# Weight products outside the feed-forwards and experts as plain fp32 matmuls, from longer landing rings

## The chip, the cores and the metric

The kernel runs on one core of one Trainium2 chip. The metric is the device time of one execution in microseconds, lower is better; the figure given is the median of the runs.

## The reference

The reference runs two networks one after the other on x of 512 tokens by 1024. The first has two layers of a diffusion-like block: adaLN modulation, a mixer (latent attention beside a convolution in the even layer, RWKV beside neighbourhood attention in the odd one), and an expert-choice mixture, with 256 context tokens beside the 512. The second has a forgetting attention, a sparse attention, and a convolutional feed-forward after each. All is float32. What the change touches are the products of activations with weights outside the feed-forwards and the experts:

```python
h = rms_norm(x, norm1_g[i]) * (1.0 + sc1) + sh1          # then h @ ev_w_in, or h @ od_w_in
...
x = x + g1 * y                                            # y ends in @ ev_w_out, or @ od_w_out
...
proj = xn @ w_in                                          # a_w_in (3 x 1024 + 16 columns), b_w_in (1024 + 48)
...
parts = (hn @ kv_w).reshape(B, T, 6, N_KV_GROUPS, HEAD_DIM)
```

Inside the latent attention stand two smaller ones, with mla_w_uq (384 to 768) and mla_w_ukv (256 to 1024). All the others have 1024 rows.

## The kernel before

The work is a row of stages. Each stage (`Stage`) has its own buffers, semaphores and a block in which every engine has its list of instructions, written out by hand; a stage ends when all engines are through. Two functions compute the weight products.

`linear` computes products of rows that lie transposed in SBUF. The weight is cut in pieces of 256 columns (PW). A "tok" job has tokens on the output's partitions: one unit is a tile of 128 tokens by up to 256 columns. A "feat" job has features there: one unit is 128 features by a range of 512 or 256 tokens. A unit is summed over K tiles of 128 rows in one of NB PSUM banks. It is used for mla_w_uq and mla_w_ukv, for the output products (`add_gated`, with ev_w_out and od_w_out), and for the second part of od_w_in (feat jobs over 512 + 256 tokens, 15 feature tiles).

`normed_linear` does the same after an RMS norm: ScalarE squares and takes the root, VectorE divides (`normed`), TensorE turns the tile (`turn_ps`, eight turns of 128 by 128), and gains and shifts are applied on the way from PSUM. It is used for ev_w_in, the first part of od_w_in, a_w_in, kv_w (with the compression of keys as a "guest" in the same stage) and b_w_in.

Both multiply float32 numbers by three fp32r products. Every weight piece is split: ScalarE copies it to an fp32r tile (`w_hi`, L798 and L590), VectorE subtracts this from the piece (`w_lo`, L873 and L608). The rows are split too (`h1T_hi`, `h1T_low`, `mixedT_hi`, `mixedT_lo`, L879, L903, L615). TensorE then sums, for each unit,

```python
for j, (x, v) in enumerate(((hh, wh), (hh, wl), (hl, wh))):
    for k in range(K):
```

In `normed_linear` a tile with a shift goes over a buffer `shifted` (L894). Pieces land in a ring of RING slots, 3 by default, 2 for ev_w_in, kv_w and the second part of od_w_in; SP issues the load of a slot again when the piece in it is split. The weights of the two output products and of the mla products are loaded a stage or more ahead (`Early`). In the odd layer the low parts of the rows are stored to DRAM after the first part of od_w_in and loaded again for the second (`low_from`).

Plain fp32 matmuls stand in other stages before the change too. L2992 (norms of RWKV's keys) has four groups by two ranges of 512 and 256 columns, each one matmul with the 128 by 128 `pair_ones` as its weights; L3062 has such products of 512 columns; the experts (L2044, L2056) are plain fp32 on 64 or 32 columns of the array.

`norm_turn` norms and turns the rows for the two mla products, while an adaLN modulation (`mod`, `ada_ring`) and taps of the convolution (`taps`, on VectorE) run beside it.

Of the kernel before, what the change touches and what calls it, by code (L numbers as in the profile page):

```python
# [7 lines left out]
F32 = mybir.dt.float32  # L8
# [6 lines left out]
P = 128  # L15
# [333 lines left out]
def norm_turn(nc, x, width, outT, segments, ident, keep=None, lowT=None, early=None, mod=None, chunks=(), first=False,  # L349
              taps=None):  # L350
# [10 lines left out]
    with Stage(nc) as st:  # L361
        junk = st.sb("squares", [P, width])
        xn = keep if keep is not None else st.sb("normed", [P, n, width])
# [12 lines left out]
        hi_ready = st.sem("hi_ready")  # L376
        low_ready = st.sem("low_ready")
        shifted = lowT is not None and segments[0][3] is not None
        part = st.sb("low_unshifted", [P, 4, 512]) if shifted else None
        units = [(first, count, gain, shift, k) for first, count, gain, shift in segments for k in range(K)]  # L380
        mod_ps = [st.ps(f"ada_ps{i}", [P, 512]) for i in range(4 if mod is not None else 0)]
        block = st.block()

        @block.sync
        def _(sp):
            if first:
                mod.load_first(sp)
            if early is not None:
                early.load_first(sp)
            if mod is not None:  # L390
                mod.sync(sp, chunks)
                mod.store(sp, chunks)

        @block.scalar
        def _(act):
# [8 lines left out]
            if mod is not None:  # L404
                mod.keep_partial(act, chunks[0], mod_ps)
            if lowT is not None:
                u = 0
                for first, count, gain, shift in segments:
                    for k in range(K):
                        act.wait_ge(turned, u + 1)  # L410
                        to, src = outT[:, k, first * P:(first + count) * P], ps[u % 4][:, 0:count * P]
                        if shift is None:
                            ins = nc.scalar.activation(to, src, ACT.Copy, scale=gain[:, k:k + 1])
                        else:
                            ins = nc.scalar.activation(to, src, ACT.Identity, scale=gain[:, k:k + 1],
                                                       bias=shift[:, k:k + 1])
                        ins.then_inc(hi_ready, 1)
                        u += 1
            if mod is not None:
                mod.keep_partial(act, chunks[1], mod_ps)  # L420
                mod.keep_total(act, chunks[0], mod_ps)
                mod.keep_total(act, chunks[1], mod_ps)

        @block.vector
        def _(dve):
            if taps is not None:
                taps.add(dve, 6)
# [8 lines left out]
            u = 0  # L436
            for first, count, gain, shift in segments:
                for k in range(K):
                    dve.wait_ge(turned, u + 1)
                    to = outT[:, k, first * P:(first + count) * P]  # L440
                    if lowT is not None:
                        dve.wait_ge(hi_ready, u + 1)
                        low = lowT[:, k, first * P:(first + count) * P]
                        if shifted:
                            if u >= 4:
                                dve.wait_ge(low_ready, u - 3)
                            low = part[:, u % 4, 0:count * P]
                        ins = nc.vector.scalar_tensor_tensor(
                            out=low, in0=ps[u % 4][:, 0:count * P],
                            scalar=gain[:, k:k + 1], in1=to.bitcast(F32), op0=ALU.mult, op1=ALU.subtract)  # L450
                    elif shift is None:
                        ins = nc.vector.tensor_scalar(to, ps[u % 4][:, 0:count * P], gain[:, k:k + 1], None, ALU.mult)
                    else:
                        ins = nc.vector.tensor_scalar(to, ps[u % 4][:, 0:count * P], gain[:, k:k + 1],
                                                      shift[:, k:k + 1], ALU.mult, ALU.add)
                    ins.then_inc(kept, 1)
                    u += 1
                    if taps is not None:
                        taps.add(dve, 2)
            if taps is not None:  # L460
                taps.add(dve, 10)
            if shifted:
                dve.wait_ge(low_ready, len(units))

        @block.gpsimd
        def _(pool):
            for u, (first, count, gain, shift, k) in enumerate(units if shifted else ()):
                pool.wait_ge(kept, u + 1)
                nc.gpsimd.tensor_scalar(lowT[:, k, first * P:(first + count) * P], part[:, u % 4, 0:count * P],
                                        shift[:, k:k + 1], None, ALU.add).then_inc(low_ready, 1)  # L470

        @block.tensor
        def _(pe):
            u = 0
            if mod is not None:
                mod.partial(pe, chunks[0], mod_ps)
# [3677 lines left out]
```

## Time and profile before

| what | value |
|---|---|
| median of 3 runs | 4164.89 us (4163.84 to 4169.29) |
| profiled execution, span | 4167.8 us (no time of its own is listed beside it) |
| TensorE matmul busy | 3632.9 us, 87% |
| TensorE weight load busy | 2565.1 us, 62% |
| VectorE busy | 1958.1 us, 47% |
| ScalarE busy | 1143.7 us, 27% |
| GpSimd busy | 648.3 us, 16% |
| mean granted TensorE clock | 0.941 |

The stages with weight products stand at about 46 to 194 us (ev_w_in), 240 to 285 (the mla products), 498 to 575 (ev_w_out), 1199 to 1321 and 1414 to 1552 (od_w_in, first and second part), 2070 to 2123 (od_w_out), 2672 to 2831 (a_w_in), 3389 to 3448 (kv_w) and 3463 to 3536 (b_w_in). Busy times of matmuls overlap at their ends, so a group's sum of durations is more than the time that it takes; the distance between starts tells that.

### The profile page before, as it was taken

What the parts mean: (1) busy time and instruction counts of PE and PEld (TensorE: products, weight loads), DVE (VectorE), ACT (ScalarE), POOL (GpSimd) and SP (SyncE); (2) the same over time, 40 slices, a digit from 0 to 9 for tenths busy, and PEclk for the clock granted to TensorE, in tenths of its full rate; (3) what the DMA queues carried; (4) which work ended last, traced back from release to release, by engine and by line L of the source; (5) the groups of instructions that cost most, each with busy time, mean ns of one, the idle gap of its engine ahead of it and who ended that gap; (6) DMA issues with size and microseconds to landing.
All of it is one profiled execution on the core that took longest, in us unless ns stands there. A gap on an engine that the chain in (4) does not pass through costs nothing. (4 is left out here: it accounts for less than half of the span.)

```text
span 4167.8 us, 71056 instructions
## 1 busy us (share of the span) xinstructions
PE 3632.9 (87%) x29972; PEld 2565.1 (62%) x29972; DVE 1958.1 (47%) x3688; ACT 1143.7 (27%) x2375; POOL 648.3 (16%) x687
## 2 busy tenths in 40 slices
PE   5978878999979897989769777798899997899999
PEld 4845663444448783858553222396788776677877
DVE  4688751001045556756640000255477445656762
ACT  2124510000023413434310000225432223663221
POOL 0014400111102301525200000014100001430000
PEclk8998888999989998989889999999999998999999
DMA  4142248999941213010269999810123221012322
GB/s 171 58 162 63 77 185 315 394 395 394 394 146 80 89 49 115 4 43 4 95 233 401 402 401 400 309 56 21 63 91 96 91 93 43 22 47 66 96 91 81
DMA packets 195492, 660.04 MB, mean 158 GB/s; under 512 B 27708, under 2 KB 86076, under 8 KB 145368
## 3 DMA queue, kind: packets, MB, share of 16 engines
q1 hardware_dynamic: 182392, 621.16, 39.7%
q0 software_dynamic: 12784, 34.35, 3.2%
q8 instruction: 238, 3.90, 0.4%
q14 instruction: 78, 0.64, 0.0%
HBM read 626.01 MB, written 29.44 MB: 157 GB/s over the span
## 5 line engine op out<-in xcount | busy, mean ns | idle before, releaser
L3488 DVE TENSOR_TENSOR ffn_w_lo<-ffn_landing,ffn_w_hi 128x1024 fp32r<-128x1024 f32 x128 | 156.9, 1226 | 295.7 <-ACT ffn_w_hi L3466 295.7
L3437 PE MATMUL ffn_ps<-ffn_inT_hi,ffn_w_hi 128*128 128x512 f32 x704 | 279.2, 397 | 3.5 <-PEq L70 3.5
L3437 PE MATMUL ffn_ps<-ffn_inT_lo,ffn_w_hi 128*128 128x512 f32 x704 | 278.1, 395 | 0.0
L3437 PE MATMUL ffn_ps<-ffn_inT_hi,ffn_w_lo 128*128 128x512 f32 x704 | 277.4, 394 | 0.0
L2044 PE MATMUL up_ps<-w_quarter,rowsT 128*64 128x512 f32 x1024 | 235.9, 602 | 38.5 <-DMA w_quarter<-in_moe_w 38.4
L2044 PE MATMUL down_ps<-w_quarter,hiddenT 128*64 128x512 f32 x1024 | 236.4, 601 | 32.3 <-DMA w_quarter<-in_moe_w 30.3
L2044 PE MATMUL gate_ps<-w_quarter,rowsT 128*64 128x512 f32 x1024 | 236.6, 608 | 27.6 <-DMA w_quarter<-in_moe_w 18.8
L1960 POOL DMA_INDIRECT summed_dram<-gains_then_rows,part_row x48 | 74.7, 1557 | 932.1 <-DVE gains_then_rows L2174 927.2
L2104 ACT ACTIVATE rowsT<-misc_ps 128x384 f32<-128x384 f32 (+1 forms) x64 | 27.9, 438 | 603.9 <-PE misc_ps L2033 602.3
L2167 DVE TENSOR_TENSOR gain_then_hidden<-up_ps,gain_then_hidden 128x768 f32<-128x768 f32 (+1 forms) x32 | 26.4, 825 | 352.2 <-PE up_ps L2056 181.3
L2044 PEld LDWEIGHTS down_ps<-w_quarter,hiddenT 128*64 128x64 f32 x1024 | 68.6, 136 | 190.5 <-issue 129.9
L3466 ACT ACTIVATE ffn_w_hi<-ffn_landing 128x1024 fp32r<-128x1024 f32 x128 | 134.9, 1054 | 183.3 <-PE ffn_ps L3450 165.5
L2044 PEld LDWEIGHTS up_ps<-w_quarter,rowsT 128*64 128x64 f32 x1024 | 67.8, 137 | 184.0 <-issue 109.3
L2044 PEld LDWEIGHTS gate_ps<-w_quarter,rowsT 128*64 128x64 f32 x1024 | 69.6, 139 | 174.8 <-issue 119.9
L2174 DVE SCALAR_TENSOR_TENSOR gains_then_rows<-down_ps,part_gates,row_gain 128x512 f32<-128x512 f32 (+1 forms) x48 | 30.3, 659 | 311.9 <-PE down_ps L2056 170.4
L1530 ACT ACTIVATE probT<-probT_ps 128x384 f32<-128x384 f32 (+3 forms) x336 | 145.9, 455 | 96.9 <-PE probT_ps L1485 95.4
L2160 DVE COPY hiddenT<-misc_ps 128x512 f32<-128x512 f32 (+1 forms) x48 | 27.4, 599 | 306.1 <-PE misc_ps L2074 306.1
L3437 PEld LDWEIGHTS ffn_ps<-ffn_inT_hi,ffn_w_hi 128*128 128x128 f32 x704 | 133.5, 190 | 34.5 <-issue 4.2
L3437 PEld LDWEIGHTS ffn_ps<-ffn_inT_hi,ffn_w_lo 128*128 128x128 f32 x704 | 133.4, 190 | 31.0
L3437 PEld LDWEIGHTS ffn_ps<-ffn_inT_lo,ffn_w_hi 128*128 128x128 f32 x704 | 133.6, 190 | 29.3
L1567 DVE TENSOR_REDUCE negmax<-score_ps 128x1 f32<-128x128 f32 (+4 forms) x240 | 131.0, 546 | 27.8 <-PE score_ps L1475 26.2
L2112 ACT ACTIVATE gain_then_hidden<-gate_ps 128x768 f32<-128x768 f32 (+1 forms) x32 | 22.6, 705 | 380.2 <-PE misc_ps L2074 360.0
(727 smaller groups left out, 8348.0 us busy)
## 6 DMA issues: line engine op xcount, KB each, us to landing
w_quarter<-in_moe_w SPq DMA_DIRECT2D x384, 1024.0 KB, 18.1
ffn_landing<-in_f_w_up SPq DMA_DIRECT2D x88, 512.0 KB, 3.5
ada_ring<-in_ada_w SPq DMA_DIRECT2D x80, 512.0 KB, 5.4
ffn_landing<-in_f_w_down SPq DMA_DIRECT2D x44, 512.0 KB, 3.5
w_landing<-in_od_w_in SPq DMA_DIRECT2D x13, 1024.0 KB, 6.1
w_landing<-in_a_w_in SPq DMA_DIRECT2D x12, 1024.0 KB, 5.0
ada_landing<-in_ada_w SPq DMA_DIRECT2D x8, 1024.0 KB, 12.5
w_landing<-in_ev_w_in SPq DMA_DIRECT2D x6, 1024.0 KB, 5.7
```

Source lines behind the costliest of these rows:

```text
L1530: nc.scalar.activation(pT[:, i % ST, a:b], pt[k % 2][:, 0:b - a], ACT.Copy).then_inc(tkept, 1)
L1567: nc.vector.reduce_max(mx[:, m:m + 1], score(i, 0, n), AX_X, negate=True).then_inc(maxed, 1)
L1960: nc.gpsimd.indirect_dma_start(out=to, out_offset=bass.IndirectOffsetOnAxis(ap=pidx[:, part, e:e + 1], axis=0), in_=ys[e % 2][:, cols], in ...
L2044: mm = nc.tensor.matmul(out[n * 64:(n + 1) * 64, 0:LW], v[:, k, 0:LR], land[c][:, kk, n * LW:(n + 1) * LW], start=(k == 0), stop=(k == KD ...
L2104: nc.scalar.activation(xs[:, half * HK:(half + 1) * HK, :], misc[half][:, 0:HK * R].rearrange("p (k r) -> p k r", k=HK), ACT.Copy).then_in ...
L2112: nc.scalar.activation(hid[:, 0:W], p1[:, 0:W], ACT.Silu).then_inc(silu_ready, 1)
L2160: nc.vector.tensor_copy(hT[:, :, r0:r0 + r].rearrange("p (n j) r -> p j n r", n=n), misc[part][:, 0:KD * r].rearrange("p (j n r) -> p j n ...
L2167: tt(hid[:, 0:W], p3[:, 0:W], hid[:, 0:W], ALU.mult).then_inc(hid_ready, 1)
L2174: last = nc.vector.scalar_tensor_tensor(out=ys[e % 2][:, cols], in0=py[:, cols], scalar=gall[:, part, e:e + 1], in1=g2r[:, cols], op0=ALU. ...
L3437: mm = nc.tensor.matmul(ps[c % 4][:, :], w[:, c % NP, cols], h[:, k, :], start=(k + i == 0), stop=(k == KD - 1 and i == 2))
L3466: nc.scalar.activation(wh[:, c % NP, :], land[:, c % NL, :], ACT.Copy).then_inc(hi_ready, 1)
L3488: nc.vector.tensor_tensor(wl[:, c % NP, :], land[:, c % NL, :], wh[:, c % NP, :].bitcast(F32), ALU.subtract).then_inc(split, 1)
```

## The change

All weight products in `linear`, `normed_linear` and what calls them take the float32 tiles as they are. Nothing is split; the tiles `w_hi`, `w_lo`, the low rows and the buffer `shifted` go, with their semaphores, and so do the store and reload of the low rows in the odd layer. TensorE waits for a piece's landing and SP for the units summed with the piece before in the slot. In `normed_linear` ScalarE now makes the left four of a tile's eight row blocks and VectorE the right four, both straight from PSUM to the float32 `h`. The rings are 6 long by default in `normed_linear` (3 before), 5 for ev_w_in (2), 3 for kv_w (2), 6 in the second part of od_w_in (2). `norm_turn` keeps its rows with ScalarE alone. The feed-forwards, the experts and the attentions' own products stay as they were.

```diff
@@ linear
-                    sp.wait_ge(split, c - RING + 1)
+                    sp.wait_ge(summed, before[c - RING + 1])
...
-            for k in range(len(low_landed)):
-                pool.dma_start(hl[:, k, :], low_from[:, k, :]).then_inc(low_landed[k], 16)
...
-                pe.wait_ge(split, c + 1)
+                pe.wait_ge(landed[c % RING], 16 * (c // RING + 1))
...
-                    for j, (x, v) in enumerate(((hh, wh), (hh, wl), (hl, wh))):
-                        for k in range(K):
...
+                    for k in range(K):
+                        if job[0] == "tok":
+                            t = unit[0]
+                            mm = nc.tensor.matmul(ps[u % NB][:, 0:b - a], h[:, k, t * P:(t + 1) * P],
+                                                  land[:, c % RING, k, 0:b - a], start=(k == 0), stop=(k == K - 1))
+                        else:
+                            f, (r0, r1) = unit
+                            mm = nc.tensor.matmul(ps[u % NB][:, 0:r1 - r0], land[:, c % RING, k, f * P - a:(f + 1) * P - a],
+                                                  h[:, k, r0:r1], start=(k == 0), stop=(k == K - 1))
...
-        @block.scalar
-        def _(act):
-            def hi_part(c):
...
-                    nc.scalar.activation(wh[:, c % RING, :, 0:b - a], land[:, c % RING, :, 0:b - a], ACT.Copy) \
-                        .then_inc(hi_ready, 1)
...
-            def lo_part(c):
...
-                    nc.vector.tensor_tensor(wl[:, c % RING, :, 0:b - a], land[:, c % RING, :, 0:b - a],
-                                            wh[:, c % RING, :, 0:b - a].bitcast(F32), ALU.subtract).then_inc(split, 1)
...
@@ normed_linear
-def normed_linear(nc, x, segments, h, w, jobs, ident, heads=(), RING=3, beside=(), early=None, arrived=None, guest=None,
-                  conv=None):
+def normed_linear(nc, x, segments, h, w, jobs, ident, heads=(), RING=6, beside=(), arrived=None, guest=None, conv=None):
...
-                        pe.wait_ge(rows_split if not shifted else moved, 2 * (i - 2) + half + 1)
+                        pe.wait_ge((left_rows, right_rows)[half], i - 1)
...
+            def left_half(i):
                 t = tiles[i]
                 gain, shift = column[t]
...
+                act.wait_ge(turned, 2 * i + 1)
+                for k in range(HK):
+                    to, src = h[:, k, t * P:(t + 1) * P], tp[i % 2 * 2][:, k, :]
+                    if shift is None:
+                        ins = nc.scalar.activation(to, src, ACT.Copy, scale=gain[:, k:k + 1])
+                    else:
+                        ins = nc.scalar.activation(to, src, ACT.Identity, scale=gain[:, k:k + 1], bias=shift[:, k:k + 1])
+                ins.then_inc(left_rows, 1)
...
+            def right_half(i):
                 t = tiles[i]
                 gain, shift = column[t]
...
+                dve.wait_ge(turned, 2 * i + 2)
+                for k in range(HK, KD):
+                    to, src = h[:, k, t * P:(t + 1) * P], tp[i % 2 * 2 + 1][:, k - HK, :]
+                    if shift is None:
+                        ins = nc.vector.tensor_scalar(to, src, gain[:, k:k + 1], None, ALU.mult)
+                    else:
+                        ins = nc.vector.tensor_scalar(to, src, gain[:, k:k + 1], shift[:, k:k + 1], ALU.mult, ALU.add)
+                ins.then_inc(right_rows, 1)
...
@@ the odd layer, second part of od_w_in
-                    ("feat", 1024, 512, rg, shifted(VF, 0, 8)), ("feat", 1536, 384, rg, shifted(T, 0, 12))], RING=2,
-                   low_from=low_dram, beside=odd_loads)
...
+                ("feat", 1024, 512, rg, shifted(VF, 0, 8)), ("feat", 1536, 384, rg, shifted(T, 0, 12))], RING=6,
+               beside=odd_loads)
```

On TensorE, the stage of ev_w_out (`lin_ps_14`; the two rows ahead of it are turns of the stage before) begins like this before the change, and goes on in the same way to its end:

```order
L1754 MATMUL columns_ps_13<-ident,normed 128x128 x24
L70 UNCONDITIONAL_BRANCH
L550 UNCONDITIONAL_BRANCH
L578 MATMUL lin_ps_14<-w_hi,mixedT_hi 128x256 x8
L578 MATMUL lin_ps_14<-w_lo,mixedT_hi 128x256 x8
L578 MATMUL lin_ps_14<-w_hi,mixedT_lo 128x256 x8
L578 MATMUL lin_ps_14<-w_hi,mixedT_hi 128x256 x8
L578 MATMUL lin_ps_14<-w_lo,mixedT_hi 128x256 x8
```

After the change the same stage reads, with what stands before and behind it:

```order
L1572 MATMUL columns_ps_13<-ident,normed 128x128 x24
L70 UNCONDITIONAL_BRANCH
L484 UNCONDITIONAL_BRANCH
L496 MATMUL lin_ps_14<-ev_w_out_landing,mixedT 128x256 x192
L70 UNCONDITIONAL_BRANCH
L1799 UNCONDITIONAL_BRANCH
L1823 MATMUL up_ps<-ident,normed_rows 128x128 x8
```

The 24 fp32r matmuls of a unit are now 8 plain ones, 192 in the stage's 24 units.

On VectorE, the head of the first part of od_w_in (stage 17), from its third norm on, was before the change:

```order
L863 RECIPROCAL inverse_root<-inverse_root 128x1
L866 TENSOR_SCALAR normed<-x,inverse_root 128x1024
L894 TENSOR_SCALAR shifted<-turn_ps_17,gm_1,modT 128x128 x8
L879 TENSOR_TENSOR h1T_low_1a<-shifted,h1T_hi 128x4x128
L873 TENSOR_TENSOR w_lo<-w_landing,w_hi 128x2048
L894 TENSOR_SCALAR shifted<-turn_ps_17,gm_1,modT 128x128 x4
L879 TENSOR_TENSOR h1T_low_1a<-shifted,h1T_hi 128x4x128
```

and after it (x8 are four blocks of the first tile and four of the second):

```order
L717 RECIPROCAL inverse_root<-inverse_root 128x1
L720 TENSOR_SCALAR normed<-x,inverse_root 128x1024
L732 TENSOR_SCALAR h1T<-turn_ps_17,gm_1,modT 128x128 x8
L717 RECIPROCAL inverse_root<-inverse_root 128x1
L720 TENSOR_SCALAR normed<-x,inverse_root 128x1024
L732 TENSOR_SCALAR h1T<-turn_ps_17,gm_1,modT 128x128 x4
```

The subtractions for the low rows and for w_lo are gone from VectorE's list, and half of a tile's blocks have moved to ScalarE.

## Rows read from the trace of the kernel before

**Rows 1.** The page, part 1: busy us (share of the span) xinstructions

```profile
PE 3632.9 (87%) x29972; PEld 2565.1 (62%) x29972; DVE 1958.1 (47%) x3688; ACT 1143.7 (27%) x2375; POOL 648.3 (16%) x687
```

**Rows 2.** By stretch: PE, PEld, DVE, ACT, POOL busy, PEclk, DMA, GB/s

```profile
62.40:193.50 131.10, 125.18 (x840) 115.81 (x840) 85.13 (x163) 23.49 (x26) 0.00 (x0) 0.97 0.12 37
498.00:575.00 77.00, 71.20 (x576) 71.03 (x576) 37.24 (x59) 13.12 (x10) 2.95 (x5) 0.94 0.15 49
1424.90:1552.40 127.50, 127.50 (x720) 112.38 (x720) 68.78 (x94) 12.60 (x7) 0.00 (x0) 0.98 0.21 68
2686.00:2831.00 145.00, 144.67 (x1184) 141.11 (x1184) 73.86 (x124) 36.06 (x50) 19.20 (x8) 0.98 0.21 67
2200.00:2670.00 470.00, 369.47 (x1622) 115.85 (x1618) 33.38 (x47) 19.72 (x43) 37.03 (x29) 0.99 1.00 394
```

**Rows 3.** Timeline at stage heads: start us, us, engine line op [idle <-releaser]

```profile
62.40 2.04 PE L771 MATMUL lin_ps<-w_hi,h1T 128*128 128x256 f32 x8 [6.10 <-DVE h1T_low L879]
...
498.18 1.91 ACT L590 ACTIVATE w_hi<-ev_w_out_landing 128x2048 fp32r<-128x2048 f32 x1 [0.34 <-PEq L70]
...
503.70 2.05 PE L578 MATMUL lin_ps<-w_hi,mixedT_hi 128*128 128x256 f32 x8 [7.42 <-DVE mixedT_lo L615]
...
1210.05 1.91 ACT L798 ACTIVATE w_hi<-w_landing 128x2048 fp32r<-128x2048 f32 x1 [0.94 <-DMA w_landing<-in_od_w_in]
...
1216.31 2.04 PE L771 MATMUL lin_ps<-w_hi,h1T_hi 128*128 128x256 f32 x8 [7.16 <-DVE h1T_low_1a L879]
...
1420.59 1.91 ACT L590 ACTIVATE w_hi<-w_landing 128x2048 fp32r<-128x2048 f32 x1 [8.50 <-DMA w_landing<-in_od_w_in]
...
1424.88 3.79 PE L578 MATMUL lin_ps<-h1T_hi,w_hi 128*128 128x512 f32 x8 [11.11 <-DVE w_lo L608]
...
1430.05 1.92 ACT L590 ACTIVATE w_hi<-w_landing 128x2048 fp32r<-128x2048 f32 x1 [7.54 <-DMA w_landing<-in_od_w_in]
...
2683.93 2.29 DVE L873 TENSOR_TENSOR w_lo<-w_landing,w_hi 128x2048 fp32r<-128x2048 f32 x1 [1.14 <-ACT w_hi L798]
...
2686.28 2.07 PE L771 MATMUL lin_ps<-w_hi,haT 128*128 128x256 f32 x8 [2.77 <-DVE w_lo L873]
...
3441.08 9.93 PE L3691 MATMUL turn_ps<-cmp_w,blocks 128*64 128x256 f32 x64 [3.15 <-DVE blocks L3653]
```

**Rows 4.** Timeline of PE alone, in a_w_in (2700) and od_w_in (1460)

```profile
2700.39 2.04 PE L771 MATMUL lin_ps<-w_hi,haT 128*128 128x256 f32 x16
...
2703.20 0.98 PE L771 MATMUL lin_ps<-w_hi,haT 128*128 128x256 f32 x7
...
1460.53 2.00 PE L578 MATMUL lin_ps<-h1T_hi,w_hi 128*128 128x512 f32 x8
...
1466.00 1.11 PE L578 MATMUL lin_ps<-h1T_hi,w_hi 128*128 128x256 f32 x8
...
1468.87 2.00 PE L578 MATMUL lin_ps<-h1T_hi,w_hi 128*128 128x512 f32 x8
```

**Rows 5.** Timeline: plain fp32 products on the full array, PE and PEld

```profile
1567.26 5.43 PE L2992 MATMUL norm_ps<-squares,pair_ones 128*128 128x512 f32 x16 [0.38 <-DVE squares L2977]
...
1568.22 0.62 PEld L2992 LDWEIGHTS norm_ps<-squares,pair_ones 128*128 128x128 f32 x3 [0.24 <-issue]
...
1569.51 0.62 PEld L2992 LDWEIGHTS norm_ps<-squares,pair_ones 128*128 128x128 f32 x3 [0.24 <-issue]
...
2050.78 3.60 PE L3062 MATMUL mean_ps<-lora_in,g 128*128 128x512 f32 x8
```

**Rows 6.** Timeline: VectorE's first rows, shifted (od_w_in) and not (a_w_in)

```profile
1205.80 2.64 DVE L894 TENSOR_SCALAR shifted<-turn_ps,gm,modT 128x128 f32<-128x128 f32 x8
...
2680.63 2.16 DVE L903 SCALAR_TENSOR_TENSOR haT<-turn_ps,a_norm,haT 128x128 fp32r<-128x128 f32 x8
```

**Rows 7.** Waits of PE in ev_w_in and in od_w_in: us in total, times, longest

```profile
PE lin_ps L771 <- DVE h1T_low L879: 12.0, 4, 6.1
...
PE lin_ps L771 <- DVE h1T_low_1a L879: 13.3, 4, 7.2
```

More of the change, by code:

```diff
@@ L375, in norm_turn @@
         kept = st.sem("kept")
[L376 to L381, printed above, removed]
+        mod_ps = [st.ps(f"ada_ps{i}", [P, 512]) for i in range(4)]
         block = st.block()
@@ L387, in _ @@
                 mod.load_first(sp)
[L388 to L392, printed above, removed]
+            early.load_first(sp)
+            mod.sync(sp, chunks)
+            mod.store(sp, chunks)
         @block.scalar
@@ L435, in _ @@
                     .then_inc(normed, 1)
[L436 to L470, printed above, removed]
+            taps.add(dve, 10 + 4 * K)
         @block.tensor
@@ L474, in _ @@
             u = 0
-            if mod is not None:
-                mod.partial(pe, chunks[0], mod_ps)
-            for first, count, gain, shift in segments:
+            mod.partial(pe, chunks[0], mod_ps)
+            for first, count, gain in segments:
                 pe.wait_ge(normed, first - t0 + count)
@@ L504, in linear @@
     pieces = [(job, a, min(a + PW, job[2])) for job in jobs for a in range(0, job[2], PW)]
-    whole_tiles = sorted({t for job in jobs for t in job[3]}) if whole is not None else []
     def units(piece):
@@ L669, in normed_linear @@
         xn = st.sb("normed", [P, 2, D])
-        shifted = any(shift is not None for _, shift in column.values())
-        part = st.sb("shifted", [P, 2, HK, P]) if shifted else None
         ss, rs, eps = st.sb("sum_squares", [P, nt]), st.sb("inverse_root", [P, nt]), st.sb("eps", [P, 1])
@@ L700, in _ @@
             for c, (job, a, b) in enumerate(pieces):
-                if early is not None and c < RING:
-                    continue
                 if c >= RING:
-                    sp.wait_ge(split, c - RING + 1)
+                    sp.wait_ge(summed, before[c - RING + 1])
                 sp.dma_start(land[:, c % RING, :, 0:b - a], wv[:, :, job[1] + a:job[1] + b]).then_inc(landed[c % RING], 16)
-                if guest is not None and c == RING - 1:
+                if guest is not None and c == min(RING, len(pieces)) - 1:
                     guest.load(sp)
@@ L2370, in keep @@
             return nc.vector.tensor_tensor(to, to, tmp[:, i, 0:b - a], ALU.add)
[L2372 to L2373 removed]
+        linear(nc, inT, K, w, [("tok", 0, D, tiles, keep)], beside=beside, then=then, early=early, residual=x_landed)
 def split_pieces(w):
```

337 lines of the change are left out of this document (91 added, 246 removed).

## The prediction

> **What bounds the kernel now.** I first read the page: TensorE is busy for 87% of the span, VectorE for 47%, ScalarE for 27% [rows 1]. So a change on VectorE and ScalarE counts only where TensorE waits for them, and a change in TensorE's own work counts nearly in full. Next comes the table by stretch [rows 2]. Its first four stretches are weight products alone (ev_w_in, ev_w_out, the second part of od_w_in, a_w_in), and in each TensorE is busy for 92 to 100% (71.20 of 77 us, 127.50 of 127.5) while VectorE stands at 48 to 65% and ScalarE at 10 to 25%. So these stages are TensorE's, and the splitting of weights (ScalarE's w_hi, VectorE's w_lo) runs beside them, except at their heads. The rows of the heads, in the order of time [rows 3], show it: TensorE sits idle until the first piece and the first rows are split.
>
> **The products: three fp32r become one fp32.** The stages hold these products (one k of 128 rows; the counts follow from the loops: pieces of 256 columns, times token tiles or feature tiles and token ranges, times k):
> ev_w_in 160 of 256 columns, 64 of 512, 48 of 160; mla_w_uq 54 and mla_w_ukv 48 of 256; ev_w_out 192 of 256; od_w_in first part 256 of 256; od_w_in second part 120 of 256 and 120 of 512; od_w_out 128 of 256; a_w_in 384 of 256 and 8 of 512; kv_w 64 and 16; b_w_in 128 and 8. Together 1534 of 256, 216 of 512, 48 of 160.
>
> Now: the duration of one matmul is no price, since they overlap; the starts are. 24 fp32r matmuls (8 products) take 2703.20 - 2700.39 = 2.81 us in a_w_in, and 2.87 us (1466.00 to 1468.87) in od_w_in, so 351 to 359 ns for three; I take 355. With 512 columns 24 take 1466.00 - 1460.53 = 5.47 us, 684 ns for three; I take 690, chosen a little above, since four rows of one unit are a short sample [rows 4]. For 160 columns no row is shown; three lie between three streams of 160 columns and the 351 ns of the 256 ones, and I take 315.
>
> After: a plain fp32 product. This kernel has eight on the full 128 by 128 array, at L2992, alternately of 512 and of 256 columns, with a weight load each. The trace shows x16 matmul records for the 8, so a product is two records, with two weight loads. The pattern of weight loads of 1568.22 us comes again at 1569.51: 1.29 us for one product of 512 and one of 256 columns [rows 5]. That is 768 columns, 1.68 ns a column: 859 ns for 512, 430 ns for 256, and 269 ns for 160. That the rate holds in long runs is seen at L3062, where eight records of 512 columns take 3.60 us with the tail of the last. One record by itself should last about 0.6 us (an estimate), which leaves 3.0 / 7 = 0.43 us a record, 0.86 a product [rows 5].
>
> So each product of 256 columns costs 75 ns more, of 512 columns 169 ns more, of 160 columns 46 ns less: 1534 x 0.075 + 216 x 0.169 - 48 x 0.046 = 115.1 + 36.5 - 2.2 = **149 us more on TensorE**. The bounds are 70 and 79 ns (430 less 359 or 351) for the 256s: 143 to 157 us with the 160s at either end.
>
> One rule of the Trainium skill speaks against this price. "Perfetto Trace Analysis", Engine Utilization, halves the array's output rate for FP32_LOW_HIGH. If it is meant for a whole product, one of 256 columns would stream at half rate, 0.21 us as an estimate from the page, where the rows have 0.43.
>
> **What is given back: the heads.** ScalarE's w_hi of a piece (1.9 us) and VectorE's w_lo (2.3 us) go, and so do the splits of the rows.
> - ev_w_out and od_w_out: the weights landed a stage before. TensorE starts 5.5 us after ScalarE's first w_hi (498.18 to 503.70) [rows 3], and od_w_out has the same sequence. It will start at once: 2 x 5.3 = 10.6.
> - od_w_in, first part: rows and weights are both needed. At 1205.80 VectorE begins the first rows; it will make four columns there instead of eight (2.64 us for x8, so 1.3) [rows 6], and ScalarE the other four at the same time; then comes the third tile's turn, under 1 us: 1208. But piece 0 landed only at 1210.05, where ScalarE stopped waiting for its DMA. So the start moves from 1216.31 to 1210.1: 6.2 [rows 3]. ev_w_in has the same sequence, but its w_hi waited for no landing (0.94 us in od_w_in), so there the rows decide: 1216.31 - 1208.1 - 0.94 = 7.3, I take 7.1. For the three stages without a shift (a_w_in, kv_w, b_w_in) half of the 2.16 us of VectorE's rows at 2680.63 [rows 6] and the 2.29 us of w_lo at 2683.93 [rows 3] stand before the first product: 1.1 + 2.3 = 3.4 each, 10 in all.
> - od_w_in, second part: ScalarE's w_hi stopped waiting for the DMA at 1420.59, TensorE started at 1424.88: 4.3.
> - mla_w_uq and mla_w_ukv: their first pieces have K = 3 and 2 instead of 8, so 3/8 and 2/8 of 4.3: 2.7.
> - Within the first piece of the two shifted stages TensorE waits again for VectorE's low rows: 12.0 - 6.1 and 13.3 - 7.2, so 12.0 in all [rows 7]. Afterwards a tile needs 8 x 0.43 = 3.4 us and its turns on TensorE, more than before, and of VectorE half of the columns and neither subtraction, so these waits go.
> Sum: 10.6 + 6.2 + 7.1 + 10 + 4.3 + 2.7 + 12 = 53 us.
>
> **Edits at nothing or nearly.** norm_turn loses ten VectorE subtractions of under 1 us each, but its stage ends with the adaLN chain behind ada_ring's DMA and a store: I give it 2 us. After kv_w's last piece TensorE waits already for VectorE's blocks (3.15 us idle before 3441.08) [rows 3], so 2 us of its extra work hide there. Less low clock in the shifted first pieces: 2. The 3 MB store and reload of h1T_low were under TensorE's work; without them only od_w_in's landing may come a little earlier (0 to 1). The landing rings of 5 and 6: a piece takes 4 x 3.4 = 14 us or more on TensorE, against 2.7 us for 1 MB at the 394 GB/s of the expert stretch [rows 2], so a ring of 3 would be as good. Nothing waits for SP's later issues, and a slot is freed by summed instead of split, later, but six pieces ahead. If that cover failed, each late piece would cost up to the 8.50 us that ScalarE waited for a DMA at 1420.59.
>
> **Sum.** 149 - 53 - 6 = +90 us. The profiled execution has a span of 4167.8 us, 3 above the median of the runs (4164.89), whose spread is 4163.8 to 4169.3; its own time is not listed apart from the span, so I sum against the span and subtract the 3. 4167.8 + 90 - 3 = 4255; I say 4252, since the parts that I took as not hidden lean to less.
>
> **Rivals.**
> 1. *Faster: a product streams in two passes, not four.* Each of the two records (0.215 us for 256 columns) would be a product by itself. For it: a record is what other products have one of each. Against it: the count, 16 records for 8 products. The page named above would give this. The time: 1534 x (0.215 - 0.355) + 216 x (0.429 - 0.690) + 48 x (0.134 - 0.315) = -280, less 59, so 3826. It decides from a price of 0.387 us for 256 columns on (and twice that for 512): there the extra, 0.03 x (1534 + 2 x 216), equals the 59 given back. Chance 3%.
> 2. *Slower than forecast: landings take the splits' place.* Six pieces are issued at once; if they shared the DMA engines evenly, piece 0 would land with the last, some 3 x 2.7 us later, in five stages: +40, so 4292. Against it: in od_w_in's second part piece 0 landed at 1420.59 and piece 1 at 1430.05, with loads from POOL's queue between [rows 3], so earlier issues land first. Chance 7%.
> 3. *Slower: the clock.* The granted clock is 0.92 to 0.98 in these stretches and 0.99 in the expert stretch, which is plain fp32 [rows 2]. If fp32 on the full array ran 5% of its 858 us of products (1534 x 0.430 + 216 x 0.859 + 48 x 0.269) at half the clock, +43: 4295. No row speaks for it. Chance 5%.
> 4. *More is hidden*: another 25 us by VectorE's relief (evictions, head norms, taps in ev_w_in): 4227. Against it: TensorE is the busy one in all these stretches. Chance 6%.
> 5. Within the measurement's noise, by several sizes off at once: 2%.
>
> **Numbers.** The forecast (4240 to 4265) has 77%. The range takes in the bounds of the price (143 to 157), of the heads (45 to 65), and part of rivals 2 to 4: 4228 to 4280. A change under 0.2% (8 us) could not be told here from none: faster 0.03, same 0.02, slower 0.95.
>
> **What would show it.** In the profile after: L640 and L496 matmuls twice per product, 3596 in all, with a mean near 380 ns for 256 columns and 600 for 512; a_w_in 24 to 28 us longer, od_w_in's second part 24 to 27 longer (30 on TensorE less 4), ev_w_in, the first od_w_in and the two output products 1 to 10 each; the first product of ev_w_out within 1 us of the stage's start; the expert and feed-forward stretches unchanged. The forecast is wrong if 24 product pitches come out away from 0.43 us, or if TensorE waits for w_landing's DMA.

## The result, and the profile after

The changed kernel takes 4241.03 us (median of 4 runs, 4237.52 to 4245.02), the kernel before in the same comparison 4164.36 us (4162.27 to 4169.29): a ratio of 1.0175, 95% interval 1.016 to 1.0191. It is slower, as forecast, by 77 us between the medians and by 75.3 us between the two profiled spans (4167.8 and 4243.1, each from the slowest execution of its kernel), where I had summed 90. The time is 11 us under the 4252 of the forecast and only 1 us inside its range of 4240 to 4265.

The page of the changed kernel, its busy times and three of its costliest groups; they answer to [rows 1]:

```profile
PE 3766.7 (89%) x28174; PEld 2546.2 (60%) x28174; DVE 1791.4 (42%) x3491; ACT 1029.3 (24%) x2284; POOL 640.1 (15%) x678
...
L640 PE MATMUL lin_ps<-w_landing,h1T 128*128 128x256 f32 (+1 forms) x800 | 168.3, 372 | 1.4 <-DMA w_landing<-in_od_w_in 1.4
...
L640 PE MATMUL lin_ps<-w_landing,haT 128*128 128x256 f32 x768 | 166.5, 380 | 0.0
L500 PE MATMUL lin_ps<-h1T,w_landing 128*128 128x512 f32 (+1 forms) x480 | 157.3, 491 | 6.2 <-DMA w_landing<-in_od_w_in 6.2
```

TensorE has 134 us more work; VectorE and ScalarE have less, and that relief shortens only the heads and the waits for low rows in the first pieces, as the rows below and e1 show. a_w_in's 384 products of 256 columns are x768 records: two to a product. The trace has all the 3596 records that the prediction names, with a mean of 383 ns for 256 columns and 598 ns for 512.

The table by stretch, of first to last product in ev_w_in, ev_w_out, the second part of od_w_in, a_w_in and b_w_in (length; busy time and count of TensorE, its weight loads, VectorE, ScalarE, GpSimd; then the granted clock as a share of 2.4 GHz):

```profile
54.70:194.40 139.70, 139.70 (x570) 100.72 (x568) 61.12 (x130) 14.12 (x31) 0.00 (x0) 1.00 0.10 32
501.80:586.00 84.20, 84.20 (x384) 73.89 (x384) 21.83 (x48) 0.00 (x0) 2.95 (x5) 0.98 0.13 44
1435.50:1592.60 157.10, 157.08 (x480) 92.01 (x480) 54.05 (x87) 0.00 (x0) 0.00 (x0) 0.99 0.15 47
2729.50:2903.30 173.80, 173.80 (x793) 148.45 (x792) 45.19 (x93) 12.27 (x24) 18.81 (x8) 1.00 0.19 61
3539.70:3602.40 62.70, 62.70 (x281) 51.24 (x280) 22.31 (x55) 7.55 (x17) 7.05 (x3) 1.00 0.11 37
```

For ev_w_in and the second part of od_w_in [rows 2] has the same stretches of before; for the other three, cut from the first product to the last, the trace of before gives:

```profile
503.70:574.70 71.00, 71.00 (x576) 71.00 (x576) 33.60 (x56) 7.61 (x6) 0.00 (x0) 0.97 0.12 42
2686.30:2830.80 144.50, 144.50 (x1184) 141.09 (x1184) 73.62 (x122) 35.76 (x48) 19.20 (x8) 0.98 0.21 67
3473.40:3527.40 54.00, 53.99 (x416) 51.33 (x416) 33.19 (x73) 16.04 (x32) 7.19 (x3) 0.97 0.08 24
```

Two things are to be seen. The stretches grow by 8.6, 13.2, 29.6, 29.3 and 8.7 us: dearer products, less what the first pieces give back. And the clock column rises from 0.97 and 0.98 to 1.00 in three of the five, where I had counted on 2 us from it.

The timeline of the heads after, which answers to [rows 3] (start, length, then in brackets the idle time before and who ended it):

```profile
50.08 4.83 PE L620 MATMUL turn_ps<-ident,normed 128*128 128x128 f32 x24 [15.84 <-DVE normed L720]
54.75 3.62 PE L640 MATMUL lin_ps<-w_landing,h1T 128*128 128x256 f32 x16
58.20 1.04 PE L620 MATMUL turn_ps<-ident,normed 128*128 128x128 f32 x8
...
501.75 18.53 PE L496 MATMUL lin_ps<-ev_w_out_landing,mixedT 128*128 128x256 f32 x78 [1.92 <-PEq L70]
...
1221.37 5.41 PE L640 MATMUL lin_ps<-w_landing,h1T 128*128 128x256 f32 x16 [1.39 <-DMA w_landing<-in_od_w_in]
...
1435.52 14.92 PE L500 MATMUL lin_ps<-h1T,w_landing 128*128 128x512 f32 x37 [6.15 <-DMA w_landing<-in_od_w_in]
```

In ev_w_in the products now follow the turns without idle time, and no wait stands between the tiles of the first piece. Sixteen records, eight products of 256 columns, take 58.20 - 54.75 = 3.45 us: 0.216 us a record, 0.432 a product. In both parts of od_w_in the landing is what TensorE waits for now (1.39 and 6.15 us). The prediction had named such a wait as a sign that it was wrong, but its own working has the landing end both heads; the waits stand there and nowhere else in the stages, and the starts came when that working said.

Against before, from the start of the first to the start of the last product of each stage (from the timelines; "start" is how much the gap between the stage and the one ahead of it changed; the attentions, the feed-forwards and the experts stand in these gaps):

| stage | before us | after us | longer by | start | half clock, before and after |
|---|---|---|---|---|---|
| ev_w_in | 131.0 | 139.5 | 8.5 | -7.7 | 8.6, 0.0 |
| mla products | 42.4 | 48.2 | 5.8 | -3.3 | 6.5, 5.8 |
| ev_w_out | 70.9 | 84.2 | 13.3 | -5.3 | 4.2, 3.0 |
| od_w_in first | 103.9 | 114.7 | 10.8 | -6.3 | 8.4, 3.4 |
| od_w_in second | 127.3 | 156.9 | 29.6 | -5.2 | 4.6, 4.4 |
| od_w_out | 47.3 | 57.4 | 10.1 | -4.3 | 2.8, 4.6 |
| a_w_in | 144.3 | 173.5 | 29.3 | -2.9 | 6.2, 0.7 |
| kv_w | 37.1 | 42.4 | 5.3 | -2.9 | 5.3, 0.8 |
| b_w_in | 53.9 | 62.7 | 8.8 | -8.6 | 3.4, 0.0 |
| sum | 758.1 | 879.5 | 121.5 | -46.3 | 50.2, 22.6 |

"Half clock" is the time within the stage for which the trace grants TensorE 1.2 instead of 2.4 GHz. The sums, 121.5 - 46.3 = 75.2, are the whole difference of the spans but for 0.1 us: as a whole, and as far as one trace of each kernel can tell, the attentions, the feed-forwards and the experts cost the same.

### The profile page after: what moved, and what is told of

It reads as the page before. It is cut to its first block and busy times, and to the rows that moved or that the text cites. A ratio compares the mean times of both kernels' runs of the same rounds, so it can differ in the third digit from the quotient of the medians.

```text
span 4243.1 us, 67094 instructions
## 1 busy us (share of the span) xinstructions
PE 3766.7 (89%) x28174; PEld 2546.2 (60%) x28174; DVE 1791.4 (42%) x3491; ACT 1029.3 (24%) x2284; POOL 640.1 (15%) x678
## 5 line engine op out<-in xcount | busy, mean ns | idle before, releaser
L3293 DVE TENSOR_TENSOR ffn_w_lo<-ffn_landing,ffn_w_hi 128x1024 fp32r<-128x1024 f32 x128 | 156.9, 1225 | 295.2 <-ACT ffn_w_hi L3271 295.2
L1985 DVE TENSOR_TENSOR gain_then_hidden<-up_ps,gain_then_hidden 128x768 f32<-128x768 f32 (+1 forms) x32 | 26.4, 825 | 355.6 <-PE up_ps L1874 182.7
L640 PE MATMUL lin_ps<-w_landing,h1T 128*128 128x256 f32 (+1 forms) x800 | 168.3, 372 | 1.4 <-DMA w_landing<-in_od_w_in 1.4
L640 PE MATMUL lin_ps<-w_landing,haT 128*128 128x256 f32 x768 | 166.5, 380 | 0.0
L500 PE MATMUL lin_ps<-h1T,w_landing 128*128 128x512 f32 (+1 forms) x480 | 157.3, 491 | 6.2 <-DMA w_landing<-in_od_w_in 6.2
L640 PEld LDWEIGHTS lin_ps<-w_landing,h1T 128*128 128x128 f32 x800 | 147.6, 192 | 19.8 <-DMA w_landing<-in_od_w_in 1.6
L640 PEld LDWEIGHTS lin_ps<-w_landing,haT 128*128 128x128 f32 x768 | 146.3, 191 | 19.6
## 6 DMA issues: line engine op xcount, KB each, us to landing
w_landing<-in_od_w_in SPq DMA_DIRECT2D x13, 1024.0 KB, 12.5
ada_landing<-in_ada_w SPq DMA_DIRECT2D x8, 1024.0 KB, 12.5
```

The lines of the kernel that those rows point to most:

```text
L500: mm = nc.tensor.matmul(ps[u % NB][:, 0:r1 - r0], land[:, c % RING, k, f * P - a:(f + 1) * P - a], h[:, k, r0:r1], start=(k == 0), stop=(k ...
L640: mm = nc.tensor.matmul(ps[u % NB][:, 0:b - a], h[:, k, t * P:(t + 1) * P], land[:, c % RING, k, 0:b - a], start=(k == 0), stop=(k == KD - 1))
L3293: nc.vector.tensor_tensor(wl[:, c % NP, :], land[:, c % NL, :], wh[:, c % NP, :].bitcast(F32), ALU.subtract).then_inc(split, 1)
```

## The experiments

My theory after the result: the price of the products and the heads are as forecast; the 15 us that the forecast was too high are mostly the clock, since TensorE no longer idles between the turns and the first products. The rivals: the price is really lower and the new waits for landings make up the difference; the longer rings, not the missing splits, give the heads back.

To set the kernels side by side I use one sum for each. The stages' products at the full clock and at the pitches of the prediction (0.355 and 0.430 us for 256 columns, and so on) make 708.7 us before and 858.1 after. What the stages last beyond that is the excess; half of the half clock is what the clock can at most explain of it, the rest is a remainder, which holds waits, the turns between the products of first pieces, and any departure of the products from the pitches taken. Beside it stands what the traces show of TensorE without any work inside the stages: 14.7 us before, 1.2 in the changed kernel, 9.4 in e1, 31.2 in e2, 1.2 in e4, 19.5 in e5, 2.6 in e6 and 1.2 in e7.

| kernel | stages | products | excess | half clock / 2 | rest |
|---|---|---|---|---|---|
| before | 758.1 | 708.7 | 49.4 | 25.1 | 24.3 |
| changed | 879.5 | 858.1 | 21.4 | 11.3 | 10.1 |
| e1_products_only | 898.2 | 858.1 | 40.1 | 21.2 | 18.9 |
| e2_two_products | 549.3 | 472.5 | 76.8 | 32.0 | 44.8 |
| e4_short_rings | 879.9 | 858.1 | 21.8 | 11.7 | 10.1 |
| e5_fillers | 751.3 | 708.7 | 42.6 | 8.5 | 34.1 |
| e6_hybrid | 754.3 | 729.1 | 25.2 | 11.3 | 13.9 |
| e7_after_fillers | 871.5 | 858.1 | 13.4 | 2.3 | 11.1 |

(e6: 708.7 and 34 units of 8 products at 75 ns more. For e5 and e7 the filling matmuls are not counted as part of a stage.)

**e1_products_only: the dearer products alone.** Edit to the kernel before, here in `linear`, and the same in `normed_linear`:

```diff
-                    for j, (x, v) in enumerate(((hh, wh), (hh, wl), (hl, wh))):
-                        for k in range(K):
+                    for k in range(K):
...
-                                lhsT, rhs = x[:, k, cols], v[:, c % RING, k, 0:b - a]
+                            lhsT, rhs = hh[:, k, cols], wh[:, c % RING, k, 0:b - a]
...
+                        mm = nc.tensor.matmul(out, lhsT.bitcast(F32), rhs.bitcast(F32), start=(k == 0), stop=(k == K - 1))
```

> The kernel before with its whole splitting, rings, waits and order kept; only the three fp32r matmuls of each weight product become one plain fp32 matmul of the high rows by the high weights (the two products with low parts are left out of the sum, their parts are still made). Theory (the change costs the difference of the two prices, 1534 products of 256 columns at 430 against 355 ns, 216 of 512 at 859 against 690, 48 of 160 at 269 against 315, and the heads give 50 to 60 us of it back): with the heads kept in place this comes to 4164 + 149 = 4313 us, a few less where plain products hide a wait of a later piece: 4295 to 4315, so 55 to 75 slower than the changed kernel. Rival (the price is smaller than 430 against 355 and the changed kernel's time comes from its new waits for landings): 4241 or less. Rival (the heads never were on the path): 4241 as well.

Measured: 4310.21 us against 4171.06 of before in that comparison, ratio 1.0334 (1.0319 to 1.035), so 139 us more than before; by the ratios, 1.0334 against 1.0175, 66 us more than the changed kernel. The table by stretch, ev_w_in, second part of od_w_in and a_w_in:

```profile
64.00:209.70 145.70, 142.12 (x568) 101.86 (x568) 85.36 (x163) 23.39 (x26) 0.00 (x0) 0.99 0.11 33
1475.70:1633.10 157.40, 157.39 (x480) 92.08 (x480) 68.92 (x94) 12.52 (x7) 0.00 (x0) 0.98 0.18 57
2775.20:2950.00 174.80, 174.80 (x792) 149.15 (x792) 74.07 (x122) 35.65 (x48) 18.81 (x8) 0.99 0.18 55
```

The last two are within 1.0 us of the changed kernel's (157.10 and 173.80), although here VectorE still does all its splitting (68.92 and 74.07 us busy). So past the first pieces the splits were hidden altogether, and the price is the products' own. Both rivals that want the time somewhere else than in the products and heads fall.

One caution on this trace: it is of e1's fastest execution (4296.17 us; the others took 4307.92 to 4314.07). Its stages are 140.1 us longer than before's, its span only 126.5: the gaps between the stages are 13.6 us shorter, though the heads were kept. Of these 5.2 have a cause, told with the heads below; for the others no run shows one, so a sum of gaps from one trace can be off by some 8 us. The medians bear the heads out without e1's gaps: of the 66 us to the changed kernel (give or take some 9 by the intervals), 898.2 - 879.5 = 18.7 lie within the stages, which leaves 47 for the starts, where the table has 46.3 (and e4, with the same heads, 49.8).

**e2_two_products: one product less.** The kernel before, with the third matmul taken out of each loop:

```diff
-                    for j, (x, v) in enumerate(((hh, wh), (hh, wl), (hl, wh))):
+                    for j, (x, v) in enumerate(((hh, wh), (hh, wl))):
```

> The kernel before with two of the three fp32r matmuls of each product (low rows by high weights are left out of the sum; all parts are still made). Theory (the stages are bound by TensorE, so a stage's time follows its products): 1534 x 0.118 + 216 x 0.23 + 48 x 0.11 = 236 us less, 3930 us, up to 20 more where a piece's split becomes the later one. Rival (ScalarE and VectorE with their splits and keeps bind inside the stages): clearly less than that is given back, 4000 us or more.

Measured: 3970.94 us, ratio 0.952 (0.9506 to 0.9534), 200 us less where the products alone give 236. That is 21 us above the 3950 at which the theory's range ended and 29 below the rival's 4000, so neither held as put. Within the stages TensorE binds for the most part: they are 208.8 us shorter. Of the 27 us that are missing there, 20 are in the rest (44.8 against 24.3; TensorE's idle time alone rose by 16.5, from 14.7 to 31.2) and 7 at most the clock (32.0 against 25.1). What is missing beyond that lies outside the stages. The largest single wait is that of the first piece, here in the table of waits for ev_w_in (us in total, times, longest):

```profile
PE lin_ps L771 <- DVE h1T_low L879: 13.4, 5, 6.1
```

It was 12.0 before [rows 7]: the wait for low rows goes with VectorE's pace, and a shorter product only exposes more of it.

**e4_short_rings: the rings as they were.** The changed kernel with

```diff
-def normed_linear(nc, x, segments, h, w, jobs, ident, heads=(), RING=6, beside=(), arrived=None, guest=None, conv=None):
+def normed_linear(nc, x, segments, h, w, jobs, ident, heads=(), RING=3, beside=(), arrived=None, guest=None, conv=None):
...
-                ("feat", 1024, 512, rg, shifted(VF, 0, 8)), ("feat", 1536, 384, rg, shifted(T, 0, 12))], RING=6,
+                ("feat", 1024, 512, rg, shifted(VF, 0, 8)), ("feat", 1536, 384, rg, shifted(T, 0, 12))], RING=2,
```

and 2 for ev_w_in and kv_w.

> The changed kernel with its landing rings back at the lengths of before (3, and 2 for the second half of od_w_in, ev_w_in and kv_w). Theory (products set the pace, a piece lasts 14 us and more and its landing less): the time of the changed kernel within 0.2%, 4241 us. Rival (a part of what the heads gave back, or the higher granted clock, comes from the longer rings): 10 us and more above it.

Measured: 4242.0 us, against 4241.03; by the ratios (1.0163 and 1.0175, both with intervals of 0.15% to either side) the same. The longer rings do nothing for the time, and cost nothing either. They do change the landings: the median from issue to landing of od_w_in's pieces is 12.5 us with the ring of 6 (first row, the changed kernel's page) and 5.5 with the short ones (second row, this kernel's page), and the likely reason, which no run takes apart, is that many are under way together; but the first one, for which TensorE waits, is as early (6.15 and 6.3 us of idle time).

```profile
w_landing<-in_od_w_in SPq DMA_DIRECT2D x13, 1024.0 KB, 12.5
```

```profile
w_landing<-in_od_w_in SPq DMA_DIRECT2D x13, 1024.0 KB, 5.5
```

**e5_fillers: the clock alone, in the kernel before.** Fillers in TensorE's program ahead of the first product (12 to 40 of them):

```diff
+def fill(nc, to, n):
+    for _ in range(n):
+        nc.tensor.matmul(to[:, 0:P], IDENT[-1], IDENT[-1], start=True, stop=True)
...
             for i in range(3):
                 turn_tile(i)
+            fill(nc, ps[NB - 1], 28 if shifted else 12)
```

> The kernel before with small fp32 identity matmuls that nothing reads put on TensorE in the head of each stage, between the turns of the rows and the first product (28 in the first pieces with shifts, 12 in the others, 40 ahead of the second half of od_w_in, 24 ahead of the two output products), about as long as its idle time there; nothing is left out. Theory (the changed kernel gave back some 14 us because its TensorE no longer idles ahead of a stage and so keeps the 2.4 GHz clock: half clock inside the stages fell from 50 to 23 us): 5 to 14 us faster than before, 4150 to 4160 us, with less half clock at the stages' first products. Rival (the clock's half turns come from elsewhere, or filling matmuls count as nothing): 4164 within 0.2%, or slower by the filling time that was not idle.

Measured: 4169.05 us against 4171.06, ratio 0.9996 (0.9987 to 1.0005). The theory missed, and the table says how. The fillers did what they were for: half clock within the stages fell from 50.2 to 17.0 us. But the stages became only 6.8 us shorter, since the rest grew by 9.8 (24.3 to 34.1), and the first real product came later where the fillers ran over (63.50 against 62.40 in ev_w_in). ev_w_in, as this kernel has it:

```profile
63.50:194.80 131.30, 123.69 (x842) 113.79 (x840) 85.12 (x163) 23.45 (x26) 0.00 (x0) 0.99 0.12 37
```

131.30 us, where it took 131.10 at the lower clock, with 1.5 us less of busy time: in the first piece TensorE waits for VectorE's low rows, and being faster between two waits gains nothing.

By stage the picture is sharper. In ev_w_out, od_w_out, kv_w and b_w_in, where TensorE is never idle between its products, the stages became 6.8 us shorter for 15.7 us less of half clock, 0.43 for each. The two shifted stages and the second part of od_w_in together became 0.9 us longer in spite of 11.4 us less of half clock: there the waits grew by 4.7 us, nearly all of the growth in TensorE's idle time (14.7 to 19.5). So the low clock was hidden where a wait for low rows stood behind it (for their splits, or in the second part of od_w_in for their reload), and nowhere else. a_w_in, without waits, gained 1.0 us for 6.2, and the reason is another: its fp32r pitch at full clock is longer in this kernel.

```profile
2698.61 2.06 PE L782 MATMUL lin_ps<-w_hi,haT 128*128 128x256 f32 x16
...
2701.46 2.06 PE L782 MATMUL lin_ps<-w_hi,haT 128*128 128x256 f32 x16
```

24 matmuls take 2.85 us here and 2.81 before [rows 4], 118.7 against 117.3 ns for one, which makes 1.6 us over the stage's 1176; why is open.

**e7_after_fillers: the clock alone, in the changed kernel.** The same `fill`, ahead of the products in `linear` and of the turns in two stages:

```diff
             u = 0
+            fill(nc, ps[NB - 1], 5 if K < KD else 24 if early is None else 6 if h.shape[2] > SEQ else 40)
...
+            if arrived is not None:
+                fill(nc, ps[NB - 1], 40)
             for i in range(3):
                 turn_tile(i)
```

> The changed kernel with identity matmuls that nothing reads on TensorE where it still idles ahead of first products or turns (5 to 6 ahead of the mla and ev_w_out products, 24 ahead of the second half of od_w_in, 40 ahead of od_w_out and of the turns in the first half of od_w_in and in a_w_in); nothing is left out. Theory (in the changed kernel no split stands behind the clock, so less half clock shows in full: 22.6 us of it are left inside the stages, 16 of them in stages with a filler): 5 to 10 us faster than the changed kernel, 4231 to 4236. Rival (half clock inside a stage costs nothing, as it cost nearly nothing in the kernel before): 4241 within 0.2%.

Measured: 4265.88 us, ratio 1.0226 (1.021 to 1.0241) to before: 21 us slower than the changed kernel by the ratios, where I expected 5 to 10 faster. That is a fault of the experiment's size; here is od_w_out's head:

```profile
2112.16 11.42 PE L36 MATMUL lin_ps<-ident 128*128 128x128 f32 x80 [15.37 <-PEq L78]
2123.42 6.86 PE L505 MATMUL lin_ps<-od_w_out_landing,mixedT 128*128 128x256 f32 x31
```

The idle time lies ahead of the stage's first instruction, so that a filler inside the stage can't use it: forty of them take 11.3 us and hold up the products. The same happened in a_w_in (its end 4.8 us further back than od_w_out's) and less in the first part of od_w_in. Inside the stages, though, the theory got its number: half clock fell from 22.6 to 4.6 us and the stages from 879.5 to 871.5 us. 8.0 us for 18.0 of half clock, 0.44 us for each (6.3 for 12.4, 0.51, in the two parts of od_w_in and od_w_out; 1.4 for 4.9 in the mla products); in e5 it was 6.8 for 33.2, 0.20 over all stages. Where nothing waits for a split, the clock counts nearly in full, at 0.43 to 0.51; where something does, little or nothing came of it. As a way to gain time, fillers failed in both kernels.

**e6_hybrid: plain products only in first pieces.** If the heads hang on the first products alone and the loss on all of them, one can have the one without most of the other. In the kernel before, TensorE's first piece becomes plain, from rows `h` that ScalarE and VectorE write unsplit, and the low rows are made in place later, when the first piece's unit has read them:

```diff
+                if c:
+                    pe.wait_ge(split, c)
+                else:
+                    pe.wait_ge(landed[0], 16)
...
+                            if c == 0:
+                                mm = nc.tensor.matmul(out, h[:, k, cols], land[:, 0, k, 0:b - a], start=(k == 0),
+                                                      stop=(k == KD - 1))
+                                continue
...
+            def rows_lo_part(i):
+                cols = slice(tiles[i] * P, (tiles[i] + 1) * P)
+                dve.wait_ge(summed, i + 1)
+                dve.wait_ge(rows_hi, i + 1)
+                tt(hl[:, :, cols], h[:, :, cols], hh[:, :, cols].bitcast(F32), ALU.subtract).then_inc(rows_split, 1)
```

The same is done for the first piece of ev_w_out and od_w_out, whose unsplit rows are there anyway; the mla products and the second part of od_w_in stay as before.

> The kernel before with plain fp32 products in the first piece alone of the two output products and of the five stages with normed rows, from unsplit rows and the landed weights; the rows and the later pieces are split behind that piece, and all later pieces stay three fp32r matmuls. Theory (the heads that the changed kernel gives back hang only on the first products, its loss on all of them): 34 units of 8 products at 75 ns more = +20 us; heads given back as in the changed kernel -7.7 -5.3 -6.2 -4.3 -2.9 -2.9 -3 = -32; waits for the low rows in the shifted first pieces -12; 0 to -10 by less half clock: 24 to 34 us faster than before, 4130 to 4140. Rival (the moved splits meet the second piece, and the wait only moves): 4160 to 4185.

Measured: 4131.42 us (4129.21 to 4139.7, 5 runs) against 4168.84, ratio 0.9909 (0.9893 to 0.9925): 38 us faster than before, some 110 faster than the changed kernel. The expected 24 to 34 were a little short. By the trace 3.8 us of the 39.7 between the spans lie within the stages, where the dearer first units (20.4) are more than paid by fewer waits (14.7 to 2.6 us idle) and less half clock (50.2 to 22.6). The rest lies in the gaps; 10.4 of it ahead of od_w_out, where the changed kernel gained 4.3. That is 6 us more than the head explains, and no run tells why. The timeline of the head of od_w_in's first part, up to the second piece:

```profile
1191.56 4.82 PE L757 MATMUL turn_ps<-ident,normed 128*128 128x128 f32 x24 [15.63 <-DVE normed L901]
1196.87 3.72 PE L797 MATMUL lin_ps<-w_landing,h1T_whole 128*128 128x256 f32 x16 [0.48 <-DMA w_landing<-in_od_w_in]
1200.43 1.04 PE L757 MATMUL turn_ps<-ident,normed 128*128 128x128 f32 x8
...
1209.96 10.53 PE L797 MATMUL lin_ps<-w_landing,h1T_whole 128*128 128x256 f32 x48
1220.13 1.30 PE L804 MATMUL lin_ps<-w_hi,h1T_hi 128*128 128x256 f32 x8
1221.27 1.11 PE L804 MATMUL lin_ps<-w_lo,h1T_hi 128*128 128x256 f32 x8
1222.22 1.11 PE L804 MATMUL lin_ps<-w_hi,h1T_low_1a 128*128 128x256 f32 x8
```

Plain units with turns between them, and at 1220.13 the change to three fp32r matmuls, with no bracket of idle time: the splits, moved behind the first piece, are finished before the second wants them. The rival, a wait that only moves, has nothing to show. And the table by stretch for ev_w_in, od_w_in first part and a_w_in:

```profile
56.10:180.30 124.20, 124.20 (x794) 112.78 (x792) 79.87 (x142) 30.34 (x43) 0.00 (x0) 1.00 0.13 40
1196.90:1294.10 97.20, 97.20 (x744) 94.57 (x744) 53.74 (x83) 29.65 (x43) 13.04 (x6) 1.00 0.29 104
2649.60:2795.00 145.40, 145.40 (x1154) 140.47 (x1152) 75.29 (x109) 36.54 (x41) 19.21 (x8) 1.00 0.23 74
```

TensorE is busy for all of each, at the full clock, and the two shifted stages are shorter than before by 6.9 and 6.7 us in spite of dearer first units.

## Why the prediction held, and where its sum was off

**The price, 149 us: right.** The pitch measured 0.432 us for 256 columns (0.430 taken); a_w_in grew by 29.3 us from first to last product (384 x 0.075 + 8 x 0.169 = 30.2), or 26.4 with its head, and the second part of od_w_in by 29.6, or 24.4 with its head, as the text had it (24 to 28 and 24 to 27). e1 shows it apart from everything else: its stages grow by 140.1 us, of which the products make 149.4, less at most 3.9 by less half clock and some 5.4 by shorter waits (TensorE's idle time fell by 5.3). Two slips in the working change nothing: 430 less 359 is 71, and with the 160s at either end of their own bounds (219 to 351 ns for three) the price is 141 to 160 us, not 143 to 157; and rival 1 would have turned the sign from about 0.384 us on, not from 0.387. Rival 1, two passes, is out: a record streams 256 columns in 0.216 us, somewhat over half the pace of the fp32r matmul (0.118), and a product has two of them. The rule of the Trainium skill ("Perfetto Trace Analysis", Engine Utilization), output at half rate for FP32_LOW_HIGH, agrees with the trace if it is read for one record, and not for one product.

**The heads: right.** Starts came 46.3 us earlier in all. Of the terms, 10.6 for the two output products measured 9.6; 7.1 and 6.2 for the shifted stages 7.7 and 6.3; 4.3 for the second part of od_w_in 5.2; the mla products' 2.7 and norm_turn's 2 together 3.3; the three unshifted stages' 10 and the cover behind kv_w of 2 together 14.4. The last is the one that is off, and the rows between kv_w and b_w_in (8.6 of it) say why. Here are the compression's first matmuls in the changed kernel; they answer to the last of [rows 3]:

```profile
3513.51 7.13 PE L3496 MATMUL turn_ps<-cmp_w,blocks 128*64 128x256 f32 x64 [0.61 <-DVE blocks L3458]
```

The wait for VectorE's blocks fell from 3.15 to 0.61 us, so 2.5 hide there, where I had 2. The 64 matmuls themselves fell from 9.93 to 7.13 us: before, TensorE was granted 0.71 of its clock over them, and here 1.00. The 3.2 that are left are b_w_in's head, for which I had 3.4. e1, with b_w_in's head as before, gains the first two alone (0.62 us of wait, 7.13 us for the 64) and comes to 5.2. So 2.8 us of this term are the clock, and the heads of the three stages give 9, where I had 10. Single terms are not finer than this: e4, whose heads are the same, has 7.9 for od_w_out's, where the table has 4.3.

The waits for low rows, 12 in the sum, are gone: TensorE's idle time inside the two shifted stages fell from 12.1 us to nothing. The rest of the table fell by 14.2 in all stages, of which 13.5 are idle time.

**The clock, 2 us: mis-sized.** This is the step "less low clock in the shifted first pieces: 2". Half clock in the stages fell by 27.6 us, in a_w_in, kv_w and b_w_in as much as in the shifted ones, worth up to 13.8 us; at the rates that e5 and e7 measured where nothing waits, 0.43 to 0.51 us for each, 12 to 14. To this come the 2.8 us between kv_w and b_w_in. With 13.8 and the rest's 14.2 the sum closes by construction (149.4 - 13.8 - 14.2 - 46.3 = 75.1), since the rest is a remainder; with the 13.5 of idle time that the traces show by themselves in its place it comes to 75.8, against 75.3 measured. That less idling keeps the clock up is shown by e5 and e7, which filled idle time and left the rest of the program as it was. How much of the 27.6 comes from it is less sure: e1 has 7.7 us less half clock than before (50.2 to 42.5) although its heads idle as before. That the clock made some 12 us in the changed kernel follows from rates measured nearby, not from a run that takes this part alone away; e5 shows that in the shifted stages the same clock gain would have been worth nothing before, when the splits stood behind it.

**The rivals.** Landings in place of the splits (4292): no; e4 shows that the ring's length is neutral, although the median landing took twice as long. The clock lower by plain fp32 (4295): the opposite, it rose from 0.941 to 0.949 over the span. More hidden by VectorE's relief (4227): no; in e1, which has no such relief, the six stages in which TensorE is never idle are 5.2 us longer in all than the changed kernel's, and 9.9 us more of half clock is enough for that.

## What to carry to other kernels

Cheaper arithmetic that has to be prepared (splitting, casting) pays over a long stage and costs at its head: give the first piece the dear form that needs no preparation, and the rest the cheap one; here that turned a choice between +77 us and nothing into -38. Price a matmul by the distance between starts over a long run of them, and count how many records one product leaves. An idle stretch saved ahead of a stage may be worth more than its length, by the clock, but only where no other engine's wait stands behind it.

## What the runs showed of the hardware

- An us of half clock cost 0.43 to 0.51 us where TensorE alone binds (e5's four stages without waits; e7's od_w_in and od_w_out), and nothing where TensorE waited for low rows behind it (e5's shifted stages).
- TensorE kept 2.4 GHz when its turns ran straight into products, and stood at half clock for up to 8.6 us of a stage when it idled between them (ev_w_in: 8.6 before, 0.0 after). The same shows outside the stages: 64 matmuls behind kv_w took 9.93 us at a granted 0.71, behind a wait of 3.15 us, and 7.13 at 1.00, behind one of 0.61.
- Small fp32 matmuls keep the clock up, but forty of them (80 records) took 11.3 us in a stage's head, 0.14 us a record, so that they are only free if the idle time is inside the stage.
- The pitch of fp32r matmuls of 256 columns at the full clock is not one number within a trace: 117.3 ns in a_w_in, 118.3 in the first part of od_w_in and 120.0 in ev_w_out, while plain fp32 records keep 215.8 ns in all three. Why is open.
